# Float32 query products from resident blocks in a three-call expert retrieval

## The chip, the core and the metric

The kernel runs on one core of a Trainium2 chip. The time is device microseconds of one launch, as the median of several runs. Matrix products run on TensorE (PE in the profile; PEld are its weight loads), element-wise work on VectorE (DVE) and ScalarE (ACT), row gathers are issued by GpSimd (POOL) and ordinary loads by SyncE (SP). All transfers share 16 DMA engines.

## What is computed

The reference is a two-layer backbone over 256 latent tokens and 256 context tokens of width 1024. Layer 0 mixes tokens by pooling, layer 1 by a gated delta rule; after each comes an expert retrieval (`peer`), called three times: layer 0 for the context, layer 0 for the latents, layer 1 for the latents.

```
def peer(h, wq, keys, u_tab, v_tab):
...
    q = (hf @ wq).reshape(T, PEER_HEADS, 2, PEER_KEY_DIM // 2)
    s = jnp.einsum('thpd,hpkd->thpk', q, keys).astype(jnp.float32)
    s1, i1 = lax.top_k(s[:, :, 0], PEER_TOPK)
    s2, i2 = lax.top_k(s[:, :, 1], PEER_TOPK)
    cand = (s1[..., :, None] + s2[..., None, :]).reshape(T, PEER_HEADS, PEER_TOPK * PEER_TOPK)
    cidx = (i1[..., :, None] * PEER_N_KEYS + i2[..., None, :]).reshape(T, PEER_HEADS, PEER_TOPK * PEER_TOPK)
    sc, pos = lax.top_k(cand, PEER_TOPK)
...
        act = jax.nn.gelu(jnp.einsum('td,ted->te', xt, jnp.take(u_tab, et, axis=0)), approximate=False)
        return jnp.einsum('te,ted->td', gt * act, jnp.take(v_tab, et, axis=0))
```

Per token 8 heads pick 16 experts each (`et`, with softmax weights `gt`). Both layer-0 calls use the same `wq` and keys.

## The kernel before

The tokens lie in two groups of 128. One pick is one expert index per token of a group: a gather of 128 rows of 8 KB (`u` and `v` side by side, 1 MB). A call has 256 picks (`NPICK`), that is 16 units of 16 picks, a unit being one head of one token group. POOL issues the gathers (L2127) into a ring of six row buffers (`ROW_RING`). For each pick DVE takes the dot product with the token (L1636), ACT applies gelu and scales a diagonal matrix by it (L830 to L836), and PE multiplies the diagonal with the `v` half into `pY` (two 128x512 float32 products, L2560). When PE is done with a row buffer (`row_used`), POOL may gather into it again. The work for the next unit (top-16 search, index arithmetic) stands on DVE between the dots, each piece at a fixed pick.

The queries of a call are 16 blocks (`NQ`) of 128 output channels, each a 512 KB block of `wq`. A block is loaded by SP into one of four buffers `raw` (`RING`), rounded by ACT into `hi` (`split_hi`, L686), and its remainder made by DVE into `lo` (`split_lo`, L1341). The tokens are split in the same way into `h_hi` and `h_lo`. PE then adds three products for each of eight channel groups (`s_block`, L2292 to L2294). The ring is closed by `lo_ready`: block j + 4 may be loaded once the remainder of block j is made. Two blocks make the scores of one head (L2526). In the first call (g = 0, context) and the last (g = 2) the first four blocks (`QUEUED`) come ahead of the picks and the others after picks 1, 5, 9 and so on. The queries of the second call (g = 1, latents) are made inside the first, at picks 134 to 250 (`q_pick`), and their 16 blocks are loaded again. The latents' pooling mixer, whose result these queries need, is done in the first call too (`X_PICKS`, `X_ADDS`, picks 53 to 109); it uses `raw` as its work space. SP also loads 26 tiles of adaLN weights (`mod_tiles`, 512 KB each) during the first call.

Ahead of the first call stands the front: adaLN weights, the context's pooling mixer and norm. Between the second and the last call stands the delta mixer, which ends with an output projection of eight blocks and a norm. `parts` (12 blocks' worth of memory) is used only inside the second call and the delta mixer; `gated1` holds rows of the condition vector, then masks.

## Time and profile before

| | us |
|---|---|
| median of 3 runs | 2554.68 (2553.09 to 2556.12) |
| span of the profiled execution | 2549.7 |
| PE, DVE, ACT, POOL busy in it | 2158.5, 1901.9, 1103.1, 915.8 |
| moved by DMA | 923.54 MB, 362 GB/s over the span |

The span runs from the first to the last instruction of one profiled execution; the page gives no other time of that execution, and the median of the runs stands 5.0 us above it. Busy time of PE is modelled and can read as full where the engine has a little room. The DMA share is the mean busy share of the 16 DMA engines, and can read a little over 1. A row's idle time and the name behind it tell what the instruction waited for.

### The profile page before, as it was taken

How to read it: one execution, taken by the hardware profiler on the slowest of the kernel's cores; microseconds unless marked ns; L12 is line 12 of the kernel's file. 1: busy time of each engine (PE TensorE's matmuls, PEld its weight loads, DVE VectorE, ACT ScalarE, POOL GpSimd, SP SyncE). 2: the span in 40 equal slices, each digit the busy share in tenths (PEclk: the TensorE clock that was granted, in tenths of full speed). 3: DMA queues.
4: the chain of work that ended last, by engine and by line, in shares of the span. 5: the costliest groups of instructions: out<-in, count | busy, mean ns of one | idle time of the engine just before them, and what ended most of it. 6: DMA issues, size and time to landing. Idle time of an engine off the chain costs nothing.

```text
span 2549.7 us, 33287 instructions
## 1 busy us (share of the span) xinstructions
PE 2158.5 (85%) x11048; PEld 1180.7 (46%) x11048; DVE 1901.9 (75%) x5202; ACT 1103.1 (43%) x3063; POOL 915.8 (36%) x902
## 2 busy tenths in 40 slices
PE   7789997787887889888899898998879977777777
PEld 4555442343443345444445457987755522232222
DVE  5677787877877788787887878956577766777674
ACT  5445443433434345554534443633344434444333
POOL 0033333333333435553343434621223333333332
PEclk9899999999999999999999999999989999999999
DMA  9499999999999999999999996800369999999997
GB/s 365 149 410 415 406 421 419 420 405 415 415 410 420 403 405 414 418 419 402 394 379 398 378 405 240 311 19 2 109 257 420 417 422 421 419 417 417 415 411 309
DMA packets 142536, 923.54 MB, mean 362 GB/s; under 512 B 16448, under 2 KB 16608, under 8 KB 43168
## 3 DMA queue, kind: packets, MB, share of 16 engines
q0 software_dynamic: 111696, 810.17, 77.6%
q1 hardware_dynamic: 30672, 111.31, 11.5%
q8 instruction: 84, 1.38, 0.2%
q14 instruction: 84, 0.69, 0.1%
HBM read 920.35 MB, written 1.06 MB: 361 GB/s over the span
## 4 chain that ended last, share of the span: by engine, by line
PE 22%; DMA 20%; DVE 11%; issue 5%; ACT 3%; POOL 2%; POOLq 0%; DVEq 0%
DMA buf<-in_experts,buf 20%; PE pY L2560 12%; DVE buf L1636 4%; PE pY L2320 3%; PE pG L2320 2%; POOL lo L2147 2%; PE pS L2320 1%; ACT buf L836 1%; ACT buf L815 1%; PE pS L2292 1%; PE pS L2293 1%; PE pS L2294 1%; DVE buf L1445 0%; PE pY L2292 0%; PE pY L2294 0%
## 5 line engine op out<-in xcount | busy, mean ns | idle before, releaser
L2560 PE MATMUL pY<-buf 128*128 128x512 f32 x3072 | 1473.4, 614 | 315.6 <-ACT buf L836 312.0
L2127 POOL DMA_INDIRECT buf<-in_experts,buf x768 | 746.5, 972 | 1299.2 <-PE pY L2560 1233.2
L2560 PEld LDWEIGHTS pY<-buf 128*128 128x128 f32 x3072 | 543.9, 191 | 1143.3 <-ACT buf L836 699.8
L1636 DVE SCALAR_TENSOR_TENSOR buf<-pS,buf 128x1024 f32<-128x1024 f32 x384 | 468.6, 1222 | 227.2 <-DMA buf<-in_experts,buf 224.1
L1636 DVE SCALAR_TENSOR_TENSOR buf<-pG,buf 128x1024 f32<-128x1024 f32 x384 | 468.9, 1223 | 223.2 <-DMA buf<-in_experts,buf 218.5
L830 ACT ACTIVATE buf<-buf 128x1 f32<-128x1 f32 x768 | 154.7, 201 | 1027.9 <-DVE buf L1636 1026.9
L836 ACT ACTIVATE buf<-buf 128x128 f32<-128x128 f32 x768 | 296.7, 386 | 0.1
L815 ACT ACTIVATE buf<-ident,buf 128x128 f32<-128x128 f32 x768 | 296.7, 386 | 0.0
L2292 PE MATMUL pY<-h_hi,hi 128*128 128x256 f32 x480 | 151.4, 315 | 8.8 <-DVE h_lo L1280 6.9
L2293 PE MATMUL pY<-h_lo,hi 128*128 128x256 f32 x480 | 136.9, 285 | 0.0
L2294 PE MATMUL pY<-h_hi,lo 128*128 128x256 f32 x480 | 136.8, 285 | 0.0
L2292 PE MATMUL pS<-h_hi,hi 128*128 128x256 f32 x352 | 113.9, 323 | 14.1 <-DVE lo L1341 6.4
L2147 POOL TENSOR_TENSOR lo<-raw,hi 128x1024 fp32r<-128x1024 f32 x32 | 76.3, 2395 | 108.4 <-ACT hi L686 108.4
L686 ACT CAST hi<-raw 128x1024 fp32r<-128x1024 f32 x104 | 107.2, 1034 | 6.0 <-DMA raw<-in_blocks 6.0
L2293 PE MATMUL pS<-h_lo,hi 128*128 128x256 f32 x352 | 103.2, 293 | 0.0
L2294 PE MATMUL pS<-h_hi,lo 128*128 128x256 f32 x352 | 103.2, 293 | 0.0
L2292 PEld LDWEIGHTS pY<-h_hi,hi 128*128 128x128 f32 x480 | 93.2, 194 | 18.4 <-issue 10.8
L2293 PEld LDWEIGHTS pY<-h_lo,hi 128*128 128x128 f32 x480 | 93.2, 194 | 7.9 <-issue 7.9
L2294 PEld LDWEIGHTS pY<-h_hi,lo 128*128 128x128 f32 x480 | 93.0, 194 | 0.0
L658 ACT ACT_TABLE_LOAD x64 | 82.1, 1283 | 1.1
L2292 PEld LDWEIGHTS pS<-h_hi,hi 128*128 128x128 f32 x352 | 71.5, 203 | 21.2 <-issue 14.7
L2293 PEld LDWEIGHTS pS<-h_lo,hi 128*128 128x128 f32 x352 | 71.4, 203 | 5.8 <-issue 5.7
(386 smaller groups left out, 2474.6 us busy)
## 6 DMA issues: line engine op xcount, KB each, us to landing
raw<-in_blocks SPq DMA_DIRECT2D x104, 512.0 KB, 7.5
buf<-in_mod_tiles SPq DMA_DIRECT2D x30, 512.0 KB, 5.5
g<-in_mod_tiles SPq DMA_DIRECT2D x26, 512.0 KB, 8.0
buf<-in_experts,buf POOLq DMA_INDIRECT x768, 10.5
raw<-in_mod_wT SPq DMA_DIRECT2D x20, 512.0 KB, 7.5
buf<-in_mod_wT SPq DMA_DIRECT2D x20, 512.0 KB, 8.3
buf<-in_window SPq DMA_DIRECT2D x2, 1024.0 KB, 11.2
buf<-in_keysT POOLq DMA_DIRECT2D x2, 1024.0 KB, 5.2
```

Of the source, the lines that this page charges most:

```text
L686: s.copy(hi[slot][:, :, :], raw[slot][:, :, :]).then_inc(hi_ready, 1)
L815: s.activation(gate_id[:, i % DIAG_RING], ident[:, :], ACT.Copy, scale=val[:, i:i + 1]).then_inc(gate_steps, 1)
L830: s.activation(acts[:, i:i + 1], dots[:, i:i + 1], ACT.Gelu).then_inc(gate_steps, 1)
L836: s.activation(diags[:, i % DIAG_RING], gate_id[:, i % DIAG_RING], ACT.Copy, scale=acts[:, i:i + 1]).then_inc(diag_ready, 1)
L1636: v.scalar_tensor_tensor(x, h_tok[NT * i // NPICK], 1.0, x, ALU.mult, ALU.mult, accum_out=dots[:, i:i + 1]).then_inc(dotted, 1)
L2127: g_.indirect_dma_start(rows_uv[n % ROW_RING].rearrange("p a d -> p (a d)"), None, table, bass.IndirectOffsetOnAxis(expert[:, i:i + 1].bit ...
L2147: g_.tensor_tensor(lo[slot][:, :, :], raw[slot][:, :, :], hi[slot][:, :, :].bitcast(F32), ALU.subtract).then_inc(lo_ready, 1)
L2292: t_.matmul(out, hi[slot][:, c, :], h_hi[:, c, :], start=(c == 0), stop=False)
L2293: t_.matmul(out, hi[slot][:, c, :], h_lo[:, c, :], start=False, stop=False)
L2294: mm = t_.matmul(out, lo[slot][:, c, :], h_hi[:, c, :], start=False, stop=(c == NC - 1))
L2320: return t_.matmul(o, l, x, start=start, stop=stop, skip_group_check=True)
L2560: mm = t_.matmul(pY[:, 2 * r + hf, :], diags[:, i % DIAG_RING], rows_uv[n % ROW_RING][:, 1, GRP * hf:GRP * hf + GRP], start=(k == 0), stop ...
```

## The change

Query products of all three calls are made in float32 directly (`direct_block`): one product for each channel group, with the block as loaded and the tokens as normalised, in place of the three products of rounded and remainder parts. `split_hi` and `split_lo` of the 48 query blocks go, and so do the tokens' `h_hi` and `h_lo` in these calls; the tokens' transposes take one product instead of two. The delta mixer keeps its split products.

The context's blocks are loaded in the front: 0 and 1 into `parts`, 2 to 5 into `raw`, 6 to 13 into `parts` in two loads of four, and 14 and 15 into `raw` when blocks 2 and 3 have been multiplied. The ten in `parts` stay for the latents' queries, and only 2 to 5, 14 and 15 are loaded again. The last call's blocks go into `raw`, `gated1` and `parts` ahead of its gathers. Blocks after the first four follow every sixth pick (`PACE`) instead of every fourth. The pooling mixer in the first call moves 16 picks later. The first two blocks of the delta mixer's projection are split inside the second call.

```diff
-X_PICKS = (66, 67, 75, 76)
-X_ADDS = (72, 73, 88, 91)
-NORM_PICK = (96, 22)
+PACE = 6
+X_NORM = {"square": 69, "mean": 73, "root": 74, "inverse": 76, "hat": 77, "scale": 78}
+X_PICKS = (82, 83, 91, 92)
+X_ADDS = (88, 89, 104, 107)
+X_NORM2 = {"square": 109, "parts": (120, 123, 124, 125)}
+NORM_PICK = (112, 22)
...
-        norm_out = [nrm, nrm, x_pool, region(8, (NC, T))]
+        norm_out = [nrm, parts[:, 0:NC * T].rearrange("p (c t) -> p c t", c=NC), x_pool, region(8, (NC, T))]
...
-        qT_ctx = [g4_all[:, T * i:T * i + T] for i in range(RING)]
-        qT = [qT_ctx, [region(8 + i, (T,)) for i in range(RING)], qT_ctx]
+        qT_first = [region(28 + i, (T,)) for i in range(RING)]
+        qT = [qT_first, qT_first, [g4_all[:, T * i:T * i + T] for i in range(RING)]]
...
+        gated_blocks = gated1[:, :, :].rearrange("p (b c) e -> p b c e", b=2)
+        part_blocks = parts[:, :].rearrange("p (b c e) -> p b c e", b=12, c=NC)
+        q_pairs = [gated_blocks] + [part_blocks[:, b:b + 2] for b in (4, 8, 6, 10, 2)]
+        q_first = [part_blocks[:, 2 + b] for b in range(2)] + raw + [part_blocks[:, 4 + b] for b in range(2 * RING)] + raw[0:2]
+        q_last = raw + [x[:, b] for x in q_pairs for b in range(2)]
+        q_home = [q_first, q_first, q_last]
+        h_direct = norm_out[1]
+        h_of = [h_direct, h_x, h_direct]
...
+            def query_block(j, slot):
+                sp.dma_start(raw[slot][:, :, :], a["blocks"][j]).then_inc(raw_in[slot], 16)
+
+            def query_quad(j, first, signal):
+                sp.dma_start(part_blocks[:, first:first + RING], a["blocks"][j:j + RING].rearrange("o p c e -> p o c e")).then_inc(signal, 16)
+
+            def first_queries():
+
+                sp.dma_start(part_blocks[:, 2:4], a["blocks"][0:2].rearrange("o p c e -> p o c e")).then_inc(q_first_in, 16)
+                for j in range(RING):
+                    sp.wait_ge(mod_lo, (FRONT_GRP - 2) * RING + j + 1)
+                    query_block(2 + j, j)
+                sp.wait_ge(mod_done, MOD_RING + FRONT_GRP * RING)
+                query_quad(6, 4, mod_in[6])
+                query_quad(10, 8, mod_in[7])
+                for j in range(2):
+                    sp.wait_ge(block_done, RING + 2 + j + 1)
+                    query_block(NQ - 2 + j, j)
+
+            def x_query(j):
+
+                if j < 6:
+                    sp.wait_ge(res_ready, 6)
+                    query_block(j, j - 2)
+                else:
+                    sp.wait_ge(block_done, RING + NQ + 2 + j - NQ + 2 + 1)
+                    query_block(j, j - NQ + 2)
+
+            def first_conv_block(b):
+                sp.wait_ge(block_done, RING + NQ + (NQ - 2 + b if b < 2 else 2 + b) + 1)
+                sp.dma_start(raw[b][:, :, :], a["blocks"][W_IN + HEADS + b]).then_inc(raw_in[b], 16)
+
             def peer_stream():
 
-                sp.wait_ge(scores_done, HEADS)
                 loads = [(3 * TOPK + TOPK * (n // 2) + 6 + 5 * (n % 2), 0, n) for n in range(MOD_TILES[0])]
-                loads += [(q_pick(j - RING - AHEAD) + 2, 1, j) for j in range(RING + AHEAD, NQ + RING)]
-                loads += [(X_ADDS[3] + 1, 1, j) for j in range(AHEAD, RING + AHEAD)]
+                loads += [(X_ADDS[3] + 1, 1, j) for j in range(2, 6)]
+                loads += [(q_pick(j - NQ + 4) + 2, 1, j) for j in range(NQ - 2, NQ)]
+                loads += [(NPICK, 2, b) for b in range(RING)]
                 for _, kind, k in sorted(loads):
-                    if kind:
-                        sp.wait_ge(res_ready, 6)
-                        sp.wait_ge(lo_ready, L0 + k + 1)
-                        sp.dma_start(raw[k % RING][:, :, :], a["blocks"][k if k < NQ else W_IN + HEADS + k - NQ]).then_inc(raw_in[k % RING], 16)
-                    else:
+                    if kind == 0:
                         sp.wait_ge(mod_tile_used, k)
                         sp.dma_start(mod_tile, a["mod_tiles"][k]).then_inc(mod_tile_in, 16)
-
-            sp.wait_ge(mod_lo, FRONT_GRP * RING)
-            stream(0, 0, NQ)
-            for j in range(AHEAD):
-                sp.wait_ge(lo_ready, L0 + j + 1)
-                sp.dma_start(raw[j][:, :, :], a["blocks"][j]).then_inc(raw_in[j], 16)
+                    elif kind == 1:
+                        x_query(k)
+                    else:
+                        first_conv_block(k)
+
+            first_queries()
             peer_stream()
             stream_conv()
...
-            stream(KD + NKV + NIN, W_OUT, NC)
-            stream(K2, L1, NQ)
+            stream(KD + NKV + NIN, W_OUT, RING)
+
+            def query_pair(k):
+                j = L1 + RING + 2 * k
+                sp.dma_start(q_pairs[k], a["blocks"][j:j + 2].rearrange("o p c e -> p o c e")).then_inc(mod_in[k], 16)
+
+            sp.wait_ge(x_ready, 80)
+            query_pair(0)
+            stream(KD + NKV + NIN + RING, W_OUT + RING, RING)
+            for j in range(RING):
+                sp.wait_ge(lo_ready, K2 - KQ + j + 1)
+                sp.dma_start(raw[j][:, :, :], a["blocks"][L1 + j]).then_inc(raw_in[j], 16)
+            for k in range(2):
+                sp.wait_ge(block_done, K2 + 2 * k + 2)
+                query_pair(1 + 2 * k)
+                query_pair(2 + 2 * k)
+            query_pair(5)
...
+                for j in range(AHEAD):
+                    if i == 20 + 2 * j:
+                        split_hi(None, KD, j)
...
-                        q_high(g, j + AHEAD)
                         q_out(g, j)
...
-                    j = QUEUED + i // 4
-                    if g != 1 and j < NQ and i % 4 == 1:
-                        q_high(g, j + AHEAD)
-                    if g != 1 and j < NQ and i % 4 == 2:
+                    j = QUEUED + i // PACE
+                    if g != 1 and j < NQ and i % PACE == 2:
                         q_out(g, j)
-                    if g != 1 and i % 8 == 0 and 0 < i <= 4 * (NQ - QUEUED):
-                        scores_out(g, QUEUED // 2 + i // 8 - 1)
+                    if g != 1 and i % (2 * PACE) == 0 and 0 < i <= PACE * (NQ - QUEUED):
+                        scores_out(g, QUEUED // 2 + i // (2 * PACE) - 1)
...
-                    i = s.activation(h_hi[:, c, :], nrm6[:, c, :], ACT.Identity, bias=mods[:, 1, 3 * NC + c, 0:1])
+                    i = s.activation(h_direct[:, c, :], nrm6[:, c, :], ACT.Identity, bias=mods[:, 1, 3 * NC + c, 0:1])
...
-            h_low(0, nrm)
             v.memset(mark[:, 7:8], 0.0).then_inc(normed, 1)
-            for j in range(AHEAD):
-                split_lo(None, 0, j)
...
-            for f in range(2):
-                ve.wait_ge(h_hi_ready, 2 * 5 + f + 1)
-                for c in range(4 * f, 4 * f + 4):
-                    v.scalar_tensor_tensor(h_lo[:, c, :], nrm6[:, c, :], mods[:, 1, 3 * NC + c, 0:1], h_hi[:, c, :].bitcast(F32),
-                                           ALU.add, ALU.subtract).then_inc(h_split, 1)
...
-            pool.wait_ge(h_split, NC)
+            pool.wait_ge(chunks_ready, 8)
...
+            def block_in(g, j):
+
+                if g < 2 and j < 2:
+                    pe.wait_ge(q_first_in, 16)
+                elif g < 2 and j < 6:
+                    pe.wait_ge(raw_in[j - 2], 16 * ((1, 1, 1, 1), (3, 3, 2, 2))[g][j - 2])
+                elif g < 2 and j < NQ - 2:
+                    pe.wait_ge(mod_in[6 + (j - 6) // RING], 16 * (FRONT_GRP * RING // MOD_RING + 1))
+                elif g < 2:
+                    pe.wait_ge(raw_in[j - NQ + 2], 16 * (2, 4)[g])
+                elif j < RING:
+                    pe.wait_ge(raw_in[j], 16 * ((K2 + j) // RING + 1 - RAW_LESS[j]))
+                elif j % 2 == 0:
+                    pe.wait_ge(mod_in[j // 2 - AHEAD], 16 * (FRONT_GRP * RING // MOD_RING + MOD_TILES[1] // len(late_tiles) + 1))
+
+            def direct_block(g, j, out, banks):
+
+                block_in(g, j)
+                pe.wait_ge(evacuated, (0, NQ, E3)[g] + j + 3 - banks)
+                if j == 0 and g == 1:
+                    pe.wait_ge(normed, 4)
+                for c in range(NC):
+                    if j == 0 and g == 0 and c % 2 == 0:
+                        pe.wait_ge(chunks_ready, 4 + c // 2 + 1)
+                    if j == 0 and g == 2 and c % 4 == 0:
+                        pe.wait_ge(h_hi_ready, 2 * 3 + c // 4 + 1)
+                    mm = t_.matmul(out, q_home[g][j][:, c, :], h_of[g][:, c, :], start=(c == 0), stop=(c == NC - 1))
+                mm.then_inc(block_done, 1)
...
-                    s_block(None, (0, L0, K2)[g], (0, NQ, E3)[g], j, q_bank[g](j)[:, 0:T], 1 if g == 1 else 2, None if j else (0, 1, 5)[g])
+                    direct_block(g, j, q_bank[g](j)[:, 0:T], 1 if g == 1 else 2)
...
+                    if g == 1 and not r:
+                        pe.wait_ge(normed, 4)
                     for c in range(NC):
-                        for k, h in enumerate((h_hi, h_lo)):
-                            mm = t_.matmul(h_tok[r][:, c * P:(c + 1) * P], h[:, c, r * P:(r + 1) * P].bitcast(F32), ident[:, :],
-                                           start=(k == 0), stop=(k == 1), skip_group_check=True)
+                        mm = t_.matmul(h_tok[r][:, c * P:(c + 1) * P], h_of[g][:, c, r * P:(r + 1) * P], ident[:, :],
+                                       start=True, stop=True, skip_group_check=True)
```

On SP, from the last adaLN weights of the front into the first call (`raw<-in_blocks` is a load of one block, `g<-in_mod_tiles` of a weight tile), before:

```order
L589 ISA [waits lo_ready]
L589 DMA raw<-in_blocks 128x1024
L586 COMPARE_AND_BRANCH
L636 DMA raw<-in_blocks 128x1024 [waits lo_ready] x2
L630 DMA g<-in_mod_tiles 128x1024 [waits mod_tile_used,scores_done]
L630 DMA g<-in_mod_tiles 128x1024 [waits mod_tile_used] x5
L627 DMA raw<-in_blocks 128x1024 [waits lo_ready,res_ready] x4
```

and after:

```order
L640 DMA parts<-in_blocks 128x2x1024
L633 DMA raw<-in_blocks 128x1024 [waits mod_lo] x4
L636 DMA parts<-in_blocks 128x4x1024 [waits mod_done]
L636 DMA parts<-in_blocks 128x4x1024
L633 DMA raw<-in_blocks 128x1024 [waits block_done] x2
L673 DMA g<-in_mod_tiles 128x1024 [waits mod_tile_used] x8
L633 DMA raw<-in_blocks 128x1024 [waits res_ready] x4
```

The loop of 16 loads (L589, four in a round), each waiting for a remainder, has become loads that wait for the front's weights and products, and the latents' first two loads (L636 before) are gone.

On DVE, from the context's normalised chunks (128x256 x8) to the first step of the top-16 search (COPY), before:

```order
L1192 TENSOR_SCALAR buf<-buf,mods 128x256 x8
L1197 MEMSET mark 128x1
L1574 TENSOR_TENSOR h_lo<-buf,h_hi 128x512 x4
L1756 MEMSET mark 128x1
L1341 TENSOR_TENSOR lo<-raw,hi 128x1024 x4
L1362 COPY buf<-buf 128x256
```

and after:

```order
L1237 TENSOR_SCALAR parts<-buf,mods 128x256 x8
L1242 MEMSET mark 128x1
L1790 MEMSET mark 128x1
L1407 COPY buf<-buf 128x256
L1392 MEMSET mark 128x1
```

The tokens' remainders (h_lo) and four blocks' remainders (lo) no longer stand between the chunks and the search.

On PE, around the first picks of the first call (a pick is two 128x512 products; 128x256 are a query block's products), before, where a block is eight triples like the one shown:

```order
L2294 MATMUL pS<-h_hi,lo 128x256
L2560 MATMUL pY<-buf 128x512 x8
L2292 MATMUL pS<-h_hi,hi 128x256
L2293 MATMUL pS<-h_lo,hi 128x256
L2294 MATMUL pS<-h_hi,lo 128x256
```

and after:

```order
L2352 MATMUL pS<-parts,raw 128x256 x16
L2583 MATMUL pY<-buf 128x128 x4
L2618 MATMUL pY<-buf 128x512 x4
L2352 MATMUL pS<-parts,raw 128x256 x8
L2618 MATMUL pY<-buf 128x512 x12
L2352 MATMUL pS<-parts,raw 128x256 x8
L2618 MATMUL pY<-buf 128x512 x8
```

Six picks (x12) now stand between two blocks instead of four (x8), and a block is eight products instead of twenty-four.

## Rows read from the trace of the kernel before

**Rows 1.** The page, part 3: packets, MB and engine time of the two large queues.

```profile
q0 software_dynamic: 111696, 810.17, 77.6%
q1 hardware_dynamic: 30672, 111.31, 11.5%
```

**Rows 2.** Busy time by stretch: PE, PEld, DVE, ACT, POOL, PEclk, DMA share, GB/s.

```profile
75.00:100.00 25.00, 21.34 (x88) 12.49 (x85) 14.01 (x11) 9.40 (x12) 0.00 (x0) 0.80 0.28 96
100.00:125.00 25.00, 18.03 (x129) 17.75 (x129) 16.60 (x69) 9.21 (x12) 0.53 (x1) 0.80 0.49 181
130.00:841.00 711.00, 590.24 (x1924) 297.25 (x1925) 555.73 (x1525) 304.03 (x918) 254.48 (x254) 0.99 1.01 414
1878.00:2040.00 162.00, 150.75 (x603) 88.27 (x604) 121.78 (x350) 75.82 (x226) 57.93 (x62) 0.97 1.01 419
```

**Rows 3.** Timeline of POOL, one row a gather: start us, us, operation, idle time before.

```profile
126.54 1.11 POOL L2127 DMA_INDIRECT buf<-in_experts,buf  x1 [19.77 <-DVE buf L1622]
...
841.09 0.94 POOL L2127 DMA_INDIRECT buf<-in_experts,buf  x1 [1.28 <-PE pY L2560]
...
1874.67 1.09 POOL L2127 DMA_INDIRECT buf<-in_experts,buf  x1 [27.04 <-DVE buf L1622]
...
2041.60 0.94 POOL L2127 DMA_INDIRECT buf<-in_experts,buf  x1 [1.93 <-PE pY L2560]
...
2487.03 0.94 POOL L2127 DMA_INDIRECT buf<-in_experts,buf  x1 [2.03 <-PE pY L2560]
```

**Rows 4.** Timeline of DVE: remainders of query blocks, around each gather stage's first gather.

```profile
114.02 1.23 DVE L1341 TENSOR_TENSOR lo<-raw,hi 128x1024 fp32r<-128x1024 f32 x1 [4.66 <-ACT hi L686]
...
133.38 1.22 DVE L1341 TENSOR_TENSOR lo<-raw,hi 128x1024 fp32r<-128x1024 f32 x1
...
1862.45 1.23 DVE L1341 TENSOR_TENSOR lo<-raw,hi 128x1024 fp32r<-128x1024 f32 x1 [2.94 <-ACT hi L686]
...
1881.53 1.22 DVE L1341 TENSOR_TENSOR lo<-raw,hi 128x1024 fp32r<-128x1024 f32 x1
```

**Rows 5.** Timelines of DVE and PE: the context's normalised chunks and blocks 0 and 1.

```profile
100.66 2.67 DVE L1192 TENSOR_SCALAR buf<-buf,mods 128x256 f32<-128x256 f32 x8
...
107.14 0.58 PE L2292 MATMUL pS<-h_hi,hi 128*128 128x256 f32 x1 [6.42 <-DVE lo L1341]
...
115.50 0.28 PE L2294 MATMUL pS<-h_hi,lo 128*128 128x256 f32 x1
```

**Rows 6.** Timelines of ACT and PE: the last call's normalised chunks and blocks 0 and 1.

```profile
1853.36 3.30 ACT L1143 ACTIVATE h_hi<-buf,mods 128x256 fp32r<-128x256 f32 x8 [3.15 <-DVE buf L2051]
...
1855.73 0.55 PE L2292 MATMUL pS<-h_hi,hi 128*128 128x256 f32 x1 [6.03 <-DVE h_lo L2055]
...
1860.90 0.28 PE L2292 MATMUL pS<-h_hi,hi 128*128 128x256 f32 x1
...
1863.41 0.28 PE L2292 MATMUL pS<-h_hi,hi 128*128 128x256 f32 x1
```

**Rows 7.** Float32 products: timeline of PE; weight loads by line (count, busy us, mean ns).

```profile
80.84 6.18 PE L2218 MATMUL pG<-buf,cols 128*128 128x256 f32 x16
...
294.99 3.62 PE L2218 MATMUL pY<-raw,cols 128*128 128x256 f32 x16
...
321.98 1.89 PE L2251 MATMUL pY<-buf,raw 128*128 128x256 f32 x8
...
L2292 PEld LDWEIGHTS pY<-h_hi,hi 128*128 128x128 f32 x480 | 93.2, 194 | 18.4 <-issue 10.8 <-DVE h_lo L1280 7.2
...
L2251 PEld LDWEIGHTS pY<-buf,raw 128*128 128x128 f32 x32 | 6.1, 190 | 2.5 <-issue 1.9
```

**Rows 8.** Timeline of PE in the last call: a block's first product, two picks, scores.

```profile
1988.25 0.68 PE L2292 MATMUL pS<-h_hi,hi 128*128 128x256 f32 x1
...
1991.52 3.67 PE L2560 MATMUL pY<-buf 128*128 128x512 f32 x8
1995.03 1.05 PE L2526 MATMUL pY<-buf,g 128*128 128x128 f32 x8
```

More of the change, by code:

```diff
@@ L886, in sparse_peer @@
                         preload(ACT.Gelu)
-                    if after and i == (112, 32)[g]:
+                    if g == 1 and i == 32:
                         act.wait_ge(h_tokens, NT * (g + 1))
@@ L1434, in context_step @@
                 eye = chunk_mask(C_EYE)
+                for j in range(AHEAD):
+                    if i == 21 + 2 * j:
+                        split_lo(None, KD, j)
                 for j in range(NKV):
@@ L1649, in sparse_peer @@
                 if g != 1:
-                    for j in range(AHEAD):
-                        q_low(g, j + AHEAD)
                     for part in range(4):
@@ L1701, in sparse_peer @@
                         add_pooled(0, 2 * w, 2 * w + 2)
-                    if g == 0 and i in (104, 107, 108, 109):
-                        for part in ((0,), (1,), (2, 3), (4, 5))[(104, 107, 108, 109).index(i)]:
+                    if g == 0 and i in X_NORM2["parts"]:
+                        for part in ((0,), (1,), (2, 3), (4, 5))[X_NORM2["parts"].index(i)]:
                             norm_x(part)
```

93 lines of the change are left out of this document (38 added, 55 removed).

## The prediction

> **What bounds the kernel now.** I read the share of engine time by queue first, because no engine of the core stands out on the page. The gathers' queue holds the 16 DMA engines for 77.6% of the span, the ordinary loads' queue for another 11.5% [rows 1]. The busy times by stretch then show where: from 130 to 841 us, and again from 1878 to 2040 us, the DMA share is 1.01 at 414 and 419 GB/s, while no compute engine is busy for all of it [rows 2]. These are the first call (context tokens) and the first third of the last call (latents, second layer) of the expert retrieval. In both, time is bytes. The gathers' timeline gives the price of a pick: with nothing else to load, 176 gathers were issued between 2041.60 and 2487.03, so 2.531 us each [rows 3]. The first call's 256 picks took 841.09 - 126.54 = 714.6 us [rows 3]; 256 x 2.531 is 648 us, and the other 66.6 us are the loads that share the engines there. Before the first gather the opposite holds: from 75 to 125 us the DMA share is 0.28 and then 0.49 [rows 2], so bytes are almost free.
>
> **How many loads stand in the saturated stretches.** A query block (512 KB) may only be loaded into one of four buffers when the remainder (lo) of the block four places earlier is made. Four context remainders are made before the first gather at 126.54, the fourth at 114.02, and the fifth at 133.38 [rows 3, 4]. So blocks 0 to 7 of the context's 16 are loaded before the gathers and 8 after. In the last call the fourth remainder starts at 1862.45 and the fifth at 1881.53, with the first gather at 1874.67 [rows 3, 4]: again 8 and 8. The first call's stretch also carries the latents' 16 blocks, 4 blocks of the next projection and 26 tiles of weights, all of one size. That is 54 loads for 66.6 us, 1.23 us each. By bytes at 414 GB/s a block is 1.27 us; by the engine time of its queue (11.5% of 2549.7 us for 111.31 MB [rows 1]) it is 1.38 us. I take 1.25, between the two that come from this stretch; the ends are 1.23 and 1.38.
>
> **The change part by part.**
>
> *Bytes.* Ten first-layer blocks stay in memory from the context's queries to the latents': 10 loads vanish. The context's other loads move ahead: two blocks into parts behind the last adaLN weights, four into raw as its adaLN weights are used up, eight in two loads of four when the last adaLN product is done, and the last two when blocks 2 and 3 have been multiplied. So the 8 context loads leave the first call's stretch; the last two of the 16 are issued just before the first gather lands, where the engines are idle. First call: (10 + 8) x 1.25 = **-22.5 us** (ends -22.1 and -24.8). In the last call all 16 blocks are loaded before the gathers: **-10.0 us** for 8 (ends -9.8 and -11.0). The second call's loads do not change.
>
> *The way to the first gather, first call.* Now it runs: normalised chunks on DVE from 100.66, rounding on ACT, remainders on DVE, first product on PE at 107.14 (released by a remainder), last product of block 1 at 115.50 [rows 5]. After, PE multiplies the normalised chunks directly, so it starts when the first two of DVE's eight are done, at 100.66 + 2 x 0.334 = 101.3. What a float32 block of 8 products costs, the means of squares show, which have its shape (8 products 128x128 by 128x256, two rows each): 6.18 us at 80.84, mostly at the lower of the clock's two levels, and 3.62 us, with the next product 3.46 us behind, at 294.99 [rows 7]. The three-pass block before is 2.87 us on the fast level: eight steps of 0.359, of which seven lie between 1860.90 and 1863.41; the eight of block 0, from 1855.73 to 1860.90, are 0.65 each [rows 6]. So a call's block 0 runs slow and its block 1 fast, and I take the same after: 101.3 + 6.2 + 3.5 = 111.0, against 115.8. That is **-4.8 us**. Both fast gives -7.5, both slow (2 x 6.18) -2.1. What hides the new loads here is the idle stretch: once the last adaLN product is done, just before DVE's chunks at 100.66, there are 4.2 MB of blocks and 1 MB of keys to load, 12.7 us at 414 GB/s. If the keys come last, they land near 113, where the scores need them at 111.5, and the gain is about 3 us, inside the ends. The page "DMA: Bandwidth & Descriptors" of the Trainium skill (Queues, rings and completion order) says that each DMA engine takes packets in turn from the queues that have work; by that rule the keys, on another queue than the blocks, would not stand behind all 4.2 MB, and the -4.8 would stand; no row here has such a pair.
>
> *The way to the first gather, last call.* ACT's eight shifted chunks start at 1853.36 and take 3.30 us; PE starts at 1855.73, released by a remainder, and ends block 1 at 1863.8 [rows 6]. After, it can start with the first four chunks, at 1855.0, and needs 6.2 + 3.5: 1864.7, **+0.9 us** (ends -1.9 for both fast, +3.6 for both slow). The gathers find the engines free: the last pairs are issued when the output projection is multiplied, before ACT's chunks at 1853.36, and 5 MB are 12.5 us at 419 GB/s, with 21 us to go until 1874.67 [rows 2, 3].
>
> *Query picks.* A block now follows every sixth pick instead of every fourth. PE needs for a round 6 picks of 1.755 us (two, of four rows each, between 1991.52 and 1995.03 [rows 8]), a block of 3.62, half of the 1.05 us for scores [rows 8], and about 0.4 us around a block (1988.25 to 1991.52 is 3.27, not 2.87 [rows 8]): 15.1 us. DMA needs 6 x 2.531 = 15.2. Before it was 4 x 1.755 + 2.87 + 0.4 + 0.5 = 10.8 against 4 x 2.531 + 1.25 = 11.4. So PE comes within 1% of the bound in 12 rounds of each of two calls. With six row buffers a late product is mostly absorbed; I charge **+2 us**, ends 0 and +9.6 (0.4 us in each of 24 rounds, a second such switch).
>
> *At nothing.* Rounding and remainders of 48 blocks leave ACT and DVE, which did not bound; cover for what stays is the gathers. The pooling is later by 16 picks at the same places within each 16, and its results are still 9 picks ahead of the latents' first query. It needs raw, which the context's blocks hold until pick 67; that wait stands in ACT's row at pick 69 and is over by then. SP's queue now waits for context blocks 2 and 3, then for the pooling, ahead of the weight tiles; each waits for work of an earlier pick than the tile behind it. The first two projection blocks are rounded in the second call at picks 20 to 23 rather than at the end of the first, and are needed at 38.
>
> The sum: -22.5 - 4.8 - 10.0 + 0.9 + 2.0 = **-34.4 us**. The profiled span of 2549.7 becomes 2515.3. The median of the runs is 5.0 us above that span, which I keep: **2520.3 us**. All ends together give 2509.5 and 2533.9.
>
> **The rivals.**
>
> *PE takes the place of DMA in the query picks.* If a round takes PE as long as the DMA takes before, the 8 + 8 loads that move out gain nothing and only the ten kept ones and the start remain: -12.5 - 4.8 + 0.9 = -16.4, or **2538.3 us**. For it: PE is busy 150.75 of 162 us from 1878 to 2040 [rows 2], and the sums are 15.1 against 15.2. Against it: PE was at 95% of the bound before as well, and the share of DMA stayed 1.01.
>
> *Slower: the float32 weights are not hidden.* Each block loads 16 weight halves of 190 ns [rows 7], 3.04 us. Were they exposed, a block is 6.66 and a round 18.1 us. Before, 72 picks with 12 blocks cost 48 x 2.531 + 12 x 1.25 + 24 x 2.531 = 197 us in each call. The change loses from a round of (2 x 197.2 + 16.4) / 24 = 17.1 us on; at 18.1 it loses 24 us: **2579 us**. Against it: the pooling's four products at 321.98, each with weights of its own, take 1.89 us together [rows 7], where exposed weights (8 x 0.19) would make it over 3. The page "TensorE: Matmul & The Clock Gate" of the Trainium skill (Weight-path perf modes) says that fast weight loads are off for float32 weights; by that rule the new blocks would load more slowly than the old, and this rival would come nearer. The trace does not bear it out: 190 ns here, 194 for the old form [rows 7].
>
> *More than the bytes.* If a load costs more than its bytes (packets that disturb the gathers) and both starts are fast, the time falls below 2509.
>
> **How the numbers follow.** My forecast, within its ends, has 0.80. PE as the bound has 0.09, a part of it within 5 us of no change; unhidden weights 0.03; below 2509 0.06; 0.02 is left for a mishap that I have not seen. The range of 2509 to 2535 is the ends of the sum and leaves out about 0.2. A measurement of this kernel tells about 0.2%, 5 us, from no change. Faster by more: 0.93; within: 0.03; slower: 0.04.
>
> **What would show it.** The page's bytes should fall by 5.2 MB (ten blocks). The first gather should be near 122 instead of 126.5, the first call's 256 picks should take about 692 us instead of 714.6, and the first gather of the last call should stand as far behind its eight chunks as now, within 1 us. DMA share should stay at 1.0 in both stretches; if it drops below that in the first 70 picks with PE busy throughout, the PE rival is right. A float32 block should take 3.5 us, with 6 on the first of each call. I am wrong if the bytes fall and the first call's picks do not shorten by 18 us or more.

## The result, and the profile after

The changed kernel takes 2521.2 us (median of 4 runs, 2520.9 to 2524.8), the kernel before beside it 2553.9 (4 runs, 2550.4 to 2556.1): a ratio of 0.988, 95% interval 0.987 to 0.989. The profiled execution has a span of 2519.2 us, against 2549.7.

The page, parts 2 and 3, of the changed kernel (packets, MB, and engine time of the two large queues); the queue rows answer to [rows 1]:

```profile
DMA packets 140882, 918.21 MB, mean 364 GB/s; under 512 B 16080, under 2 KB 16240, under 8 KB 41520
...
q0 software_dynamic: 111696, 810.17, 78.5%
q1 hardware_dynamic: 29024, 106.06, 11.2%
```

923.54 - 918.21 = 5.33 MB less, ten blocks and a little instruction traffic; the gathers are the same 111696 packets.

Busy time by stretch of the changed kernel (columns as in [rows 2], which these answer; the last two stretches are cut where its own gathers run):

```profile
75.00:100.00 25.00, 19.89 (x82) 12.19 (x81) 13.31 (x10) 9.09 (x12) 0.00 (x0) 0.80 0.45 169
100.00:125.00 25.00, 19.78 (x98) 17.38 (x98) 12.53 (x67) 2.07 (x5) 2.20 (x3) 0.93 0.61 231
127.00:811.00 684.00, 593.46 (x1675) 300.43 (x1676) 521.89 (x1493) 275.35 (x888) 255.75 (x254) 0.99 1.01 414
1855.00:2012.00 157.00, 145.22 (x428) 78.35 (x429) 109.67 (x340) 65.28 (x215) 58.52 (x62) 0.98 1.01 413
```

The idle stretches ahead of the first gather are used more (0.28 and 0.49 became 0.45 and 0.61), and the first call is as full as before, at the same 414 GB/s: it is shorter because it moves less. Timelines of POOL and PE of the changed kernel, the rows that answer to [rows 3, 5, 6]:

```profile
103.50 0.53 POOL L2107 DMA_DIRECT2D buf<-in_keysT  x1 [71.43 <-DVE parts L1237]
123.03 1.11 POOL L2155 DMA_INDIRECT buf<-in_experts,buf  x1 [18.99 <-DVE buf L1666]
...
810.50 0.94 POOL L2155 DMA_INDIRECT buf<-in_experts,buf  x1 [1.28 <-PE pY L2618]
...
1851.92 1.09 POOL L2155 DMA_INDIRECT buf<-in_experts,buf  x1 [29.02 <-DVE buf L1666]
...
2493.46 0.94 POOL L2155 DMA_INDIRECT buf<-in_experts,buf  x1 [1.55 <-PE pY L2618]
```

```profile
100.24 0.36 PE L2310 MATMUL pS<-cols 128*128 128x2 f32 x2
101.42 7.15 PE L2352 MATMUL pS<-parts 128*128 128x256 f32 x32 [0.82 <-DVE parts L1237]
112.50 1.47 PE L2583 MATMUL pY<-buf 128*128 128x128 f32 x8 [3.94 <-DMA buf<-in_keysT]
...
1831.21 9.97 PE L2352 MATMUL pS<-parts,raw 128*128 128x256 f32 x32 [5.51 <-ACT parts L1188]
...
1880.66 3.62 PE L2352 MATMUL pS<-parts,gated 128*128 128x256 f32 x16
1884.11 7.03 PE L2618 MATMUL pY<-buf 128*128 128x512 f32 x16
1890.98 1.05 PE L2583 MATMUL pY<-buf,g 128*128 128x128 f32 x8
1891.87 3.79 PE L2618 MATMUL pY<-buf 128*128 128x512 f32 x8
1895.49 3.62 PE L2352 MATMUL pS<-parts 128*128 128x256 f32 x16
```

The gathers' rows, with the row of 100.24 (PE's last tiny products of the front, ahead of the context's norm) as a mark, cut any of these kernels into four pieces that can be compared, free of the 4.6 us by which that mark itself moves between executions (97.9 to 102.5 in the 14 traces). From the same rows of every trace, in us (e1 to e12 are the experiments below; the mark to the first gather is the start of the first call, the second and fourth pieces are the picks of the first and last call, and the third is the second call with the delta mixer):

| kernel | mark to 1st gather | 1st to 257th | 257th to 513th | 513th to 768th | span | median |
|---|---|---|---|---|---|---|
| before | 26.2 | 714.6 | 1033.6 | 649.1 | 2549.7 | 2553.9 |
| changed | 22.8 | 687.5 | 1041.4 | 641.5 | 2519.2 | 2521.2 |
| e1 keys before one load | 20.8 | 692.2 | 1038.6 | 640.8 | 2516.0 | 2520.7 |
| e2 ten loaded again | 22.9 | 698.6 | 1036.9 | 640.7 | 2527.1 | 2532.8 |
| e3 context late | 20.8 | 699.6 | 1041.4 | 641.1 | 2529.9 | 2532.6 |
| e4 last call late | 23.2 | 687.7 | 1037.1 | 654.1 | 2525.6 | 2535.6 |
| e5 pace 4 | 23.1 | 693.6 | 1038.3 | 648.1 | 2530.7 | 2531.6 |
| e6 pace 7, last call | 23.1 | 687.8 | 1040.7 | 641.3 | 2520.1 | 2521.3 |
| e7 before, pooling later | 26.2 | 713.7 | 1034.4 | 649.4 | 2549.8 | 2554.3 |
| e8 border | 23.2 | 689.9 | 1034.9 | 640.6 | 2515.9 | 2519.1 |
| e9 half the products | 23.2 | 686.4 | 1038.8 | 640.5 | 2517.1 | 2520.7 |
| e10 keys before both | 19.1 | 689.3 | 1039.9 | 640.9 | 2515.1 | 2517.4 |
| e11 changed, again | 23.1 | 688.5 | 1040.0 | 641.5 | 2518.4 | 2521.1 |
| e12 e10 and e8 | 20.8 | 691.8 | 1038.9 | 640.9 | 2520.5 | 2520.7 |

Such pieces scatter too: where the code is that of the changed kernel, the first call reads 687.5 to 688.5, the piece from the 257th to the 513th gather 1036.9 to 1041.4, the last call 640.6 to 641.5. Inside the third piece, the second call's picks alone (257th to 512th gather) read 694.2 to 698.2 in the ten such kernels, and 691.9 and 692.4 in the two kernels with the old form (before and e7).

### The profile page after: what moved, and what is told of

It is laid out like the page before. It is cut to its first block, busy times and chain, and to the rows that moved or that the text cites. A ratio compares the mean times of both kernels' runs of the same rounds, so it can differ in the third digit from the quotient of the medians.

```text
span 2519.2 us, 31969 instructions
## 1 busy us (share of the span) xinstructions
PE 2165.5 (86%) x10568; PEld 1176.5 (47%) x10568; DVE 1841.5 (73%) x5138; ACT 1052.7 (42%) x3011; POOL 917.7 (36%) x902
## 2 busy tenths in 40 slices
DMA packets 140882, 918.21 MB, mean 364 GB/s; under 512 B 16080, under 2 KB 16240, under 8 KB 41520
## 3 DMA queue, kind: packets, MB, share of 16 engines
q0 software_dynamic: 111696, 810.17, 78.5%
## 4 chain that ended last, share of the span: by engine, by line
PE 22%; DMA 20%; DVE 11%; issue 5%; ACT 3%; POOL 2%; POOLq 0%; DVEq 0%
DMA buf<-in_experts,buf 20%; PE pY L2618 12%; DVE buf L1680 4%; PE pY L2377 3%; POOL lo L2175 2%; PE pS L2377 1%; PE pG L2377 1%; PE pS L2352 1%; ACT buf L872 1%; ACT buf L892 1%; DVE buf L1493 1%; PE pY L2320 0%; PE pY L2322 0%; PE pY L2321 0%; ACT L716 0%
## 5 line engine op out<-in xcount | busy, mean ns | idle before, releaser
L2320 PE MATMUL pY<-h_hi,hi 128*128 128x256 f32 x352 | 108.2, 307 | 8.8 <-DVE h_lo L1325 6.9
L2322 PE MATMUL pY<-h_hi,lo 128*128 128x256 f32 x352 | 100.6, 286 | 0.0
L2321 PE MATMUL pY<-h_lo,hi 128*128 128x256 f32 x352 | 100.6, 286 | 0.0
L2320 PEld LDWEIGHTS pY<-h_hi,hi 128*128 128x128 f32 x352 | 68.4, 194 | 14.3 <-DVE h_lo L1325 7.2
L2352 PE MATMUL pS<-parts 128*128 128x256 f32 x320 | 72.3, 379 | 0.8 <-DVE parts L1237 0.8
L2321 PEld LDWEIGHTS pY<-h_lo,hi 128*128 128x128 f32 x352 | 68.5, 195 | 3.8 <-issue 3.8
L2352 PEld LDWEIGHTS pS<-parts 128*128 128x128 f32 x320 | 60.8, 190 | 16.7 <-issue 9.5
L744 ACT CAST hi<-raw 128x1024 fp32r<-128x1024 f32 x56 | 57.8, 1036 | 5.2 <-DMA raw<-in_blocks 5.2
L2377 PE MATMUL pS<-buf 64*64 64x64 f32 (+2 forms) x768 | 47.6, 261 | 6.4 <-DVE buf L1896 3.9
L1643 DVE TENSOR_TENSOR buf<-buf,iota 128x864 f32<-128x864 f32 x46 | 50.6, 1099 | 0.0
```

Of the source, the lines that this page charges most:

```text
L2320: t_.matmul(out, hi[slot][:, c, :], h_hi[:, c, :], start=(c == 0), stop=False)
L2321: t_.matmul(out, hi[slot][:, c, :], h_lo[:, c, :], start=False, stop=False)
L2322: mm = t_.matmul(out, lo[slot][:, c, :], h_hi[:, c, :], start=False, stop=(c == NC - 1))
L2352: mm = t_.matmul(out, q_home[g][j][:, c, :], h_of[g][:, c, :], start=(c == 0), stop=(c == NC - 1))
L2377: return t_.matmul(o, l, x, start=start, stop=stop, skip_group_check=True)
```

## The experiments

**Bytes of the ten kept blocks.** The theory is that a load costs its bytes, 1.2 to 1.25 us, wherever the gathers fill the engines; the rival that loads hide beside the gathers and the gain came from lighter engines.

```diff
+                sp.wait_ge(block_done, RING + NQ)
+                sp.dma_start(part_blocks[:, f:f + n], a["blocks"][j:j + n].rearrange("o p c e -> p o c e")).then_inc(again_in, 16)
...
+                loads += [(74 + 8 * k, 3, k) for k in range(5)]
...
```

> The changed kernel, with the keeping undone alone: the ten blocks are loaded again into their own places, in five loads of two, between about pick 74 and 106 of the first call, after the last context block was multiplied; the float32 form, the early loads and the pace stay. Theory (in this stretch time is bytes, 1.23 us for a block): +12.3 us, 2533.5, all of it in the first call's 256 picks, 687.5 to about 700; bytes 5.24 MB more. Rival (the loads are hidden beside the gathers, and the gain came from the work taken off ACT, DVE and PE): 0 to +2 us.

2532.8 us (2529.0 to 2537.4), 11.6 over the changed kernel, and the first call 698.6, 10 to 11 longer. The page of this kernel has the bytes back:

```profile
DMA packets 142242, 923.45 MB, mean 365 GB/s; under 512 B 16160, under 2 KB 16320, under 8 KB 42880
```

Ten loads cost 1.0 to 1.2 us each. The rival is out: PE, ACT and DVE had the changed kernel's work.

**Where the loads stand.** Eight of the context's blocks, or ten of the last call's, are loaded as often as before, only later:

```diff
+                sp.wait_ge(row_used, 2)
                 query_quad(6, 4, mod_in[6])
+                sp.wait_ge(row_used, 14)
                 query_quad(10, 8, mod_in[7])
```

> The changed kernel, with eight context blocks (the two loads of four) held back until the gathers run: the first load until two picks are used, the second until fourteen. Theory: 8 loads move back into the saturated stretch, +9.8 us there; but the keys no longer stand behind 4.2 MB, so the first gather comes 3 to 4 us earlier, at about 119.5. Together +6 us, 2527.5. Against the first kernel of this set, which has the early keys too, +9.8 to +10.3. Rival (where a load stands does not matter, as the engines have gaps between gathers): no loss in the first 64 picks, total 3 to 4 us below the changed kernel.

```diff
-                sp.wait_ge(block_done, K2 + 2 * k + 2)
+                sp.wait_ge(row_used, 2 * NPICK + 2 + 6 * k)
                 query_pair(1 + 2 * k)
                 query_pair(2 + 2 * k)
```

> The changed kernel, with ten of the last call's blocks (five pairs) held back until its gathers run: two pairs until two picks are used, three until eight. Theory: 10 loads of 1.23 us move into the saturated stretch: +12.3 us, 2533.5, all within the first 80 picks of the last call; the first gather of that call stays at 1851.9, as the engines were free ahead of it. If the early loads delayed the start of the last call (it came 1.5 us later than before), the first gather comes up to 1.5 us earlier and the loss is 10.8. Rival (PE, at 145 of 157 us busy there, bounds the query picks, not the bytes): loads that arrive beside the gathers cost less than half, +0 to +5 us.

With the context late, the first call grows by 11.7 (699.6 against a mean of 687.9 of the four kernels with unchanged first-call picks, among them the changed one); its start is 2 to 2.4 us shorter. I had reckoned 9.8 for eight loads. SP's queue is in order, so block 14, which the changed kernel issues at 120.56, just ahead of the first gather, came behind the held loads too (at 171.37 in e3): nine loads, 1.3 us each. By the medians e3 is 11.4 us slower where 6.3 were expected; the ninth load, the price and a start that gained only 2 us make some 3 of these 5 us, and the rest is open. With the last call's ten late, that call grows by 12.6 (654.1 against 641.5), 1.26 each; its start does not come earlier. Its median is 14.4 us higher, over runs that lie 12.6 us apart (2527.6 to 2540.2), where 12.3 were expected. Where a load stands counts as much as whether it is made.

**The keys.** In the changed kernel the first scores wait 3.94 us for the keys (row of 112.50 above), with blocks 0 and 1 already multiplied.

```diff
                 query_quad(6, 4, mod_in[6])
+                sp.wait_ge(keys_in, 16)
                 query_quad(10, 8, mod_in[7])
```

> The changed kernel, with one wait more: SP issues the second load of four context blocks only when the keys have landed. In the changed kernel the first scores wait 3.94 us for the keys (112.50, issued by POOL at 103.50), although block 1 is done at 108.6. Theory (the keys share the engines with 4.2 MB of query blocks issued at 98.22 and 98.65): with 2.1 MB less in front of them the keys land near 107, the scores start at about 109, the first gather moves from 123.0 to 119.5, and the whole kernel gains 3 to 4 us: 2517.5 against 2521.2. Rival 1 (the keys need their 8.7 us by themselves, or wait for POOL): no change in the scores' start, total within 1 us of 2521. Rival 2 (something behind the scores, such as the gathers' queue or DVE's ranking, sets the first gather): scores earlier, first gather and total not.

```diff
+                sp.wait_ge(keys_in, 16)
                 query_quad(6, 4, mod_in[6])
                 query_quad(10, 8, mod_in[7])
```

> The changed kernel with both loads of four context blocks behind the keys' landing. From PE's last row sums ahead of the context's first block to the first gather the changed kernel takes 22.7 to 23.1 us, and with the keys ahead of one or both loads 20.65. Theory: 20.65 again, and the first call's 256 picks 687.5, since the 692.2 of the first kernel in these runs came with a lower granted clock (0.87 in its first 16 picks, against 0.92) and not from the loads: total 2 us below the changed kernel. Rival (the earlier start is given back, because blocks and weights then arrive beside the first gathers): the first call's picks take 690 to 692, the total is that of the changed kernel within 1 us.

Three answers on the keys' load (time from issue to landing), with 4.2 MB of blocks issued ahead of it (the changed kernel), 2.1 MB (e1) and none (e10):

```profile
DMA to landing us min/median/max: 9.0/9.0/9.0
```

```profile
DMA to landing us min/median/max: 6.3/6.3/6.3
```

```profile
DMA to landing us min/median/max: 5.0/5.0/5.0
```

Timelines of PE and POOL of e10:

```profile
101.37 7.14 PE L2353 MATMUL pS<-parts 128*128 128x256 f32 x32 [0.82 <-DVE parts L1238]
109.06 1.13 PE L2584 MATMUL pY<-buf 128*128 128x128 f32 x8 [0.55 <-ACT buf L859]
```

```profile
119.25 1.11 POOL L2156 DMA_INDIRECT buf<-in_experts,buf  x1 [15.27 <-DVE buf L1667]
```

The scores now wait for ACT's copy alone, and the first gather is 19.1 us behind the mark instead of 22.8 to 23.2. Blocks 0 and 1 together took one of two times in these traces, 7.15 or 8.83 us: the shorter in the changed kernel, e9 and e10, the longer in the other nine kernels with float32 queries. With the keys late that makes no difference to the start (22.8 with the short one, 23.1 with the long one); with the keys early it does (19.1 and 20.8, which differ by the 1.7 us of the blocks). So it is the keys that set the start of the changed kernel, and the rivals of e1 are out.

In the total it is less clear. e10 has 2517.4 (2516.9 to 2518.1) beside 2521.1 (2520.2 to 2521.7) for e11 on the same chip, but e1 has 2520.7, where 2517.5 was expected, and e12, which holds the same edit as e10, 2520.7. e1's first call read 692.2, 4.7 longer; e10's 689.3 is 0.8 over e11's, so the early keys as such do not lengthen it much, but why e1's was longer is not settled. The gain of 2 to 4 us at the start is shown; that it reaches the end is shown in one of three.

**PE in the query picks.** Two paces, and half of the work:

```diff
-PACE = 6
+PACE = 4
```

> The changed kernel with a query block behind every fourth pick instead of every sixth, in the first and the last call; the number of blocks and bytes is the same. Theory (PE is close behind the DMA engines in the query picks, and the slower pace is what keeps it behind): a round takes PE 4 x 1.755 + 3.62 + 0.5 + 0.4 = 11.5 us, and the gathers 4 x 2.531 = 10.1. PE falls behind by 1.4 us in each of 12 rounds, 17 us a call, of which the row buffers take some 5: +12 us a call, +24 in all, 2545; DMA share below 1 in the first 52 picks. Rival (bytes alone set the query picks, PE's pace is hidden): within 3 us of 2521 and the DMA share stays at 1.0.

```diff
+PACES = (6, 6, 7)
...
-                    if g != 1 and j < NQ and i % PACE == 1:
+                    if g != 1 and j < NQ and i % PACES[g] == 1:
...
```

> The changed kernel with a block behind every seventh pick in the last call alone; the first call stays. Theory (the +2 us of the prediction: at six picks PE still costs the last call something, as its call shortened by 7.5 to 8.3 us in the runs so far, not by 10): a round is then 16.8 us for PE and 17.7 for the gathers, and the last call's 255 picks take 640 us or less, 1 to 2 us below the 640.7 to 641.5 of the four kernels with pace six. Rival (at six picks PE costs nothing; the eight loads were just worth 1.0 us each): 640.7 to 641.5 again. The total cannot tell 1 us; the last call in the trace can.

```diff
+                n_c = NC // 2 if g != 1 and j >= QUEUED else NC
-                for c in range(NC):
+                for c in range(n_c):
...
```

> The changed kernel with four of the eight products left out in blocks 4 to 15 of the first and the last call (so those queries are incomplete; loads, picks, scores and gathers are as many as before). It takes some 1.7 us of PE from each of 24 rounds. Theory (with six picks the DMA engines still wait for PE here and there, since in single stretches of 10 us PE was busy for all of it and the share fell to 0.97 and 373 GB/s; that is why eight loads brought 8 us in the last call and not 10): the last call's 255 picks fall from 640.6 to 641.5 to about 639, the first call's 256 from 687.5 to about 685, both with the DMA share at 1.01 throughout. Rival (those dips come from DVE, ACT or the queue, not from PE): 641 and 687.5 again, the dips stay.

The first 52 picks of the first and of the last call, busy time by stretch (columns as in [rows 2]): the changed kernel, then pace 4, then half the products.

```profile
123.03:253.51 130.48, 118.78 (x355) 64.52 (x354) 87.70 (x266) 53.88 (x174) 49.44 (x53) 0.97 1.00 410
1851.92:1981.29 129.37, 117.84 (x350) 63.75 (x351) 87.86 (x266) 53.77 (x174) 49.35 (x52) 0.97 0.99 407
```

```profile
124.97:264.35 139.38, 131.10 (x434) 78.92 (x433) 89.07 (x271) 55.56 (x183) 50.06 (x52) 0.98 0.98 388
1856.81:1994.01 137.20, 130.40 (x430) 78.78 (x431) 89.17 (x271) 54.97 (x183) 49.65 (x52) 0.98 0.97 389
```

```profile
125.75:254.06 128.31, 107.91 (x288) 50.27 (x286) 87.05 (x265) 54.89 (x174) 49.47 (x52) 0.97 1.00 414
1850.90:1977.03 126.13, 107.46 (x284) 49.93 (x284) 87.12 (x265) 54.61 (x174) 49.21 (x53) 0.97 1.00 412
```

At pace 4 PE is the bound: its busy share goes from 91% to 94 and 95%, the rate of the engines falls from 410 and 407 to 388 and 389 GB/s, and the two calls are 5.7 and 6.6 us longer (2531.6 in all, +10.4 by the medians). That is the right sign and half the size I gave. The reason is in the rows of 1880.66 to 1895.49: one whole round without a wait takes 14.83 us with scores in it; a block takes 3.45 (to 1884.11), not 3.62 + 0.4, six picks 6.87 + 3.62 = 10.49, and scores 0.89. Scores come in every second round, so a round is 13.9 to 14.8, 14.4 in the mean, where I had 15.1, and 10.9 at pace 4, where I had 11.5. Pace 7 changes nothing (641.3). Half the products shorten the 52 picks by 2.2 and 3.2 us, but the calls by less: 686.4 against 687.5 to 688.5, and 640.5 against 640.6 to 641.5; the rest is given back in the picks behind. The median of e9, 2520.7, is that of the changed kernel (2521.2). So at six picks PE may still cost 1 to 2 us in the first call and at most 1 in the last; this rests on one trace, and such pieces scatter by 1 us. If so, it is in single stretches such as this one of the changed kernel (ten us, PE busy for all of it, the DMA engines at 373 GB/s):

```profile
1931.92:1941.92 10.00, 10.00 (x26) 4.58 (x25) 5.68 (x13) 3.71 (x14) 5.07 (x6) 1.00 0.97 373
```

**The later pooling alone**, in the kernel before (its steps 16 or 17 picks later, the split of its result 6 to 14):

```diff
-X_PICKS = (66, 67, 75, 76)
-X_ADDS = (72, 73, 88, 91)
-NORM_PICK = (96, 22)
+X_PICKS = (82, 83, 91, 92)
+X_ADDS = (88, 89, 104, 107)
+NORM_PICK = (112, 22)
...
```

> The kernel before, with the pooling's sixteen picks of delay alone (norm, products, additions, second norm; the latents' two loads behind the pooling move with it); all queries stay as they were. Theory (costed at nothing: the same work at the same places within 16 picks, covered by the gathers): the first call's picks take 714.6 us within 2, the total 2554 within 3 us. Rival (the delay holds up SP's queue of weight tiles or the latents' queries): the first call longer by 3 us or more. Rival (the later place is better by itself, so that part of the gain is the delay's): shorter by 3 us or more.

2554.3 beside 2553.9, ratio 1.0002 (0.9992 to 1.0011), the first call 713.7 (714.6 before): nothing, as the theory says.

**The border of the first two calls.** Timelines of SP's queue, first of the kernel before, then of the changed one, both rows loads of the next projection:

```profile
837.96 4.90 SPq L600 DMA_DIRECT2D raw<-in_blocks  x2
```

```profile
806.80 7.69 SPq L662 DMA_DIRECT2D raw<-in_blocks  x4
```

Before, the fifth of these blocks was issued at 837.96, ahead of the 257th gather at 841.09 [rows 3]; four others stood earlier. Now the four first are issued from 806.80 to 814.06, and the 257th gather is at 810.50: one of them stands before it, and four loads have crossed into the second call.

```diff
-                loads += [(NPICK, 2, b) for b in range(RING)]
+                loads += [(NPICK, 2, b) for b in range(2)]
+                loads += [(210, 2, b) for b in (2, 3)]
```

> The changed kernel with two of the next projection's first four loads put earlier in SP's queue, to about pick 210 of the first call, where they stood behind its end. Theory (at the border of the calls a load costs 1.23 us on whichever side it stands): the first call's 256 picks 2.5 us longer, 690, the second call's 255 2.5 us shorter, 692 to 694, total unchanged within 1 us by the trace. Rival (loads in the second call are dearer or cheaper, because PE is the busier there): the two do not cancel, total different by 2 us or more from the first pick to the last of the second call.

The first call grows by 2 (689.9 against 687.9), the second call's picks shrink by 5 (691.6 from its first to its last gather, against 696.8 and 696.6 in the two traces of the changed kernel), and so the trace was 3 us shorter over both, which is the rival's sign. The median was 2519.1 us (2516.7 to 2526.6). To see if that holds:

> The changed kernel with two edits together: both loads of four context blocks behind the keys, and two of the next projection's first four loads put to about pick 210 of the first call. Alone the first gave 2517.4 us, against 2521.1 of the changed kernel beside it; the second moved 2.5 us from the second call's first 16 picks into the first call, and its trace was 3 us shorter over both calls. Theory (at the border a load costs the same on either side, and the 3 us were of that execution): the total of the first edit alone, 2517.4 within 1.5 us. Rival (four loads in one burst at the start of the second call cost more than their bytes): 2514.5 to 2515.5.

Beside e10, the first call of e12 is 2.5 longer and the second call's picks 2.9 shorter (694.1 against 697.0). That fits loads that only change sides, 1.3 us each; but 694.2 was also read with the second call unchanged, so the 2.9 by itself does not show it. The first gather stands 1.7 later behind the mark, at the longer block time. At 2520.7 us (2518.4 to 2522.3) neither the theory's 2517.4 nor the rival's 2514.5 to 2515.5 came: there is no gain from the border, the 3 us of e8 did not come again, and why the total lies 3.3 us above e10's is only in part explained, by its later start.

**The changed kernel again.**

> The changed kernel as it is, beside the two others on one chip: the median within 2 us of 2521.2, and in its trace what of the first profile's stages repeats. If the 344.6 us between the second and the last call were part of the change, they come again; if they were of that execution, the stage takes 342.5 to 343.4, as in the kernels that have its code unchanged (before: 341.7).

2521.1 us (2520.2 to 2521.7). The pieces repeat within 1.5 us. The stage between the last gather of the second call and the first of the last call, 344.6 in the first profile, took 343.4, so a part of it was of that execution; before, it was 341.7. All twelve float32 kernels together read 342.5 to 344.8, 343.3 in the mean.

## Why the prediction came out, and where its steps did not

The time was 2521.2 where 2520.3 was forecast, but that is closer than the steps were, and in part luck. The span came out at 2519.2, not at 2515.3, so by the two spans the sum was 3.9 us too large; and the median stands 2.0 us above the span now, where I had kept the 5.0 of before. By the medians the gain is 32.7 us, and the sum was 1.7 too large. In the pieces of the table the spans differ by -3.4 - 27.1 + 7.8 - 7.5 = -30.2 us, where the sum had -34.4. The 7.8 is at the high end: the ten kernels whose code there is that of the changed one read 1039.3 in the mean, 5.3 above the mean of the two with the old form (1034.0).

*Bytes of the first call, -22.5.* The mechanism holds, shown by e2 and e3, and so does the price: over the first two calls 1.1 to 1.3 us a load. The count at the border was wrong. The step counted four blocks of the next projection in the first call, where five were issued, and said "The second call's loads do not change". Four of the five moved into it, so in the first call 18 + 4 loads left and one of the context's last two stayed (issued at 124.02, behind the first gather): 21 loads, and 27.1 us less, 1.29 each. The second call got the four, and its picks take 5 us longer in this trace (696.8 against 691.9), 4 by the means of the kernels named above. Together it is -22.1, so the sum did not notice.

*First call's start, -4.8.* It was -3.4 (22.8 against 26.2). The step had two outcomes and I took the wrong one. It said that the keys, if they came last, would land near 113 and leave about 3 us; PE's row has them at 112.50. The sum went on with blocks at 111.0, as if the keys were in time. In fact PE was done at 108.6, both blocks on the short time, and waited. What the traces show is 9.0 us for the keys with 4.2 MB of blocks issued 5 us ahead on another queue, 6.3 with 2.1 MB, and 5.0 without. The prediction had leant on the turns that the Trainium skill describes ("DMA: Bandwidth & Descriptors", Queues, rings and completion order). By that rule, taken as turns of equal bytes, an estimate is that 1 MB of blocks at about 400 GB/s adds 2.6 us to the 5.0; measured were 4.0. The same section of the Trainium skill also says that a transfer's completion signal lands only after every earlier write of that DMA engine, across its queues, which speaks against the reading I gave it; no run here tells whether the keys' data or their signal was late.

*Last call's start, +0.9.* ACT's eight chunks start at 1829.36, and the first gather is at 1851.92, 22.6 us behind them against 21.3 before [rows 3, 6]: +1.3. Blocks 0 and 1 took 9.97 us, where 6.2 + 3.5 was taken. Here the scores wait for no keys, so what the blocks take counts in full.

```profile
1829.36 3.30 ACT L1188 ACTIVATE parts<-buf,mods 128x256 f32<-128x256 f32 x8 [3.15 <-DVE buf L2084]
```

*Last call's bytes and PE, -10.0 and +2.* The last call's picks take 7.5 us less (641.5 against 649.1), 8.0 by the mean of the nine kernels with all their products and loads there in the changed kernel's way (641.0). The +2 was for both calls, and e9 finds 1 to 3 for both, most of it in the first; but I had put PE within 1% of the bound in the mean, and it is at 14.4 against 15.2, late only in single stretches. So the term that was too large is the -10.0: eight loads brought 7.5 to 9 (8 and what PE may cost), though ten put back cost 12.6. The 1 to 2 us between are not explained, and no run tried them.

*At nothing.* The pooling alone is 0 (e7). The stage between the second and the last call takes 343.3 in the mean against 341.7 and 342.0 with the old form; 1.3 of these 1.5 us are the start of the last call, charged above, so little else is left there.

*The rivals.* PE as the bound at 2538 did not come, and e5 shows where it begins: between four and six picks a block. Unhidden float32 weights did not come either: a block with its 16 weight halves takes 3.45 us, and the page has

```profile
L2352 PEld LDWEIGHTS pS<-parts 128*128 128x128 f32 x320 | 60.8, 190 | 16.7 <-issue 9.5
```

190 ns a half, as in [rows 7], beside 16 products in the same time. More than the bytes is not seen: in the calls' pieces no load was dearer than 1.3 us, and by bytes it is 1.27.

*Not run.* The float32 form was not tried without the moved loads. Undone one at a time, the loads of e2, e3 and e4 cost 11.6, 11.4 and 14.4 us, together more than the whole gain of 32.7 (e3 and e4 put back nine and ten loads, where the change had taken away seven and eight). That the form gains its time by what it allows to be kept and moved, and next to nothing by lighter engines, is argued from this sum.

## What to carry to other kernels

Where gathers fill the DMA engines, cost a change by counting the loads that stand between two gathers, and count them on both sides of every border: a load that leaves a stage may only have crossed into the next. When loads are moved into an idle stretch, look for the small transfer that the next step waits for; put it first, or let the large ones wait for it (2 to 4 us at the start here; at the end the gain was seen in one kernel of three).

## What had not been expected

A 1 MB transfer took 9.0 us instead of 5.0 because 4.2 MB had been issued on another queue 5 us ahead; with 2.1 MB ahead it took 6.3.

The same instructions of blocks 0 and 1, behind the same 0.82 us of idle time on PE, took 7.15 or 8.83 us, as the granted clock was at its upper level or fell from it. Two busy times by stretch, first of the changed kernel, then of e1:

```profile
100.00:105.00 5.00, 4.18 (x22) 3.71 (x22) 3.10 (x12) 0.00 (x0) 0.53 (x1) 1.00 0.99 385
```

```profile
100.00:105.00 5.00, 5.00 (x17) 4.11 (x16) 1.08 (x6) 0.36 (x1) 0.53 (x1) 0.66 1.02 399
```

In the first the clock is at the upper level (2.4 GHz) throughout, in the second it is a mean of both levels. In the changed kernel the clock had been lower earlier (0.77 from 90 to 95 us, 0.86 from 95 to 99) and was back at 1.00 ahead of the blocks; in e1 it stood at 1.00 from 88 to 100 us and fell inside them (0.50 from 101 to 103 us). PE had the same instructions in both; why the fall comes in one place or the other is not shown. Such a block cannot be given one price in this place. The prediction's fast end (-7.5) had the blocks right in the changed kernel; its slow end (-2.1, both blocks at 6.18) came in no trace.
